# Hybrid RWKV-7 and HGRN2 block on 8 cores: mixing of three tiles per span instead of two, with the triangular inverse on four quarters of TensorE's array

**Profiler page.** The page is one execution under the profiler, slowest core; times in us unless marked ns, Lnnn a source line. Parts: engine busy times, 40 slices in busy tenths (PEclk is TensorE's granted clock), DMA queues, the critical chain, the costliest instruction groups (busy, mean ns, idle before and its releaser), DMA issues. The chain is left out here.

```text
span 1228.7 us, 29074 instructions; the slowest of 8 cores (1216.0 to 1228.7 us)
## 1 busy us (share of the span) xinstructions
PE 1112.7 (91%) x12200; PEld 873.7 (71%) x12200; DVE 762.8 (62%) x1065; ACT 591.3 (48%) x1052; POOL 288.5 (23%) x326
## 2 busy tenths in 40 slices
PE   1999778999989999998999999898779977999997
PEld 0677556777767777776677777688778766888885
DVE  4677866568587666857767576475544646344553
ACT  3566645555545555555554555444223435433442
POOL 7232312235222233432224133121122210000000
PEclk9999979999999999998999999999889989999999
DMA  5545545334344442523434342463450248554420
GB/s 129 144 125 149 139 121 165 104 88 113 113 104 132 137 117 71 150 71 104 121 87 113 98 128 71 111 165 108 92 154 37 73 139 238 205 205 167 172 109 35
DMA packets 222161, 150.55 MB, mean 123 GB/s; under 512 B 29008, under 2 KB 212816, under 8 KB 222032
## 3 DMA queue, kind: packets, MB, share of 16 engines
q1 hardware_dynamic: 222032, 148.69, 42.8%
HBM read 120.22 MB, written 28.44 MB: 121 GB/s over the span
## 5 line engine op out<-in xcount | busy, mean ns | idle before, releaser
L73 PE MATMUL r_bank<-rows_hi,r_w_hi 128*128 128x512 f32 (+2 forms) x648 | 273.9, 423 | 22.0 <-DVE rows_lo L68 11.1
L75 PE MATMUL r_bank<-rows_hi,r_w_lo 128*128 128x512 f32 (+2 forms) x648 | 245.7, 379 | 0.0
L74 PE MATMUL r_bank<-rows_lo,r_w_hi 128*128 128x512 f32 (+2 forms) x648 | 245.6, 379 | 0.0
L73 PEld LDWEIGHTS r_bank<-rows_hi,r_w_hi 128*128 128x128 f32 x648 | 123.5, 191 | 79.4 <-issue 53.3
L68 DVE TENSOR_TENSOR r_w_lo<-rows_raw,r_w_hi 128x1024 fp32r<-128x1024 f32 x81 | 113.4, 1400 | 95.9 <-ACT r_w_hi L63 95.8
L1686 POOL TENSOR_TENSOR r_bl<-r_at,lm 128x512 f32<-128x512 f32 x80 | 119.1, 1489 | 131.7 <-PE r_bank L628 68.5
L75 PEld LDWEIGHTS r_bank<-rows_hi,r_w_lo 128*128 128x128 f32 x648 | 123.6, 191 | 24.1
L74 PEld LDWEIGHTS r_bank<-rows_lo,r_w_hi 128*128 128x128 f32 x648 | 124.0, 191 | 19.7 <-issue 4.5
L628 PEld LDWEIGHTS r_bank<-r_ts,r_bl 64*64 64x64 f32 x2560 | 84.5, 135 | 36.3 <-issue 25.7
L628 PE MATMUL r_bank<-r_ts,r_bl 64*64 64x64 f32 x2560 | 98.3, 223 | 10.9 <-DVE r_ts L1290 4.8
L967 ACT ACTIVATE r_ys<-r_bank 128x256 f32<-128x256 f32 x160 | 58.8, 382 | 91.6 <-PE r_bank L628 88.8
(11 more groups left out here) (266 smaller groups left out, 2098.1 us busy)
## 6 DMA issues: line engine op xcount, KB each, us to landing
rows_raw<-in_w_in_dram SPq DMA_DIRECT2D x81, 512.0 KB, 5.0
f_up_raw<-in_ffn_w_dram SPq DMA_DIRECT2D x22, 1024.0 KB, 8.0
channels<-in_x_t_dram SPq DMA_DIRECT2D x16, 512.0 KB, 8.8
s_rw<-r_out_bk SPq DMA_DIRECT2D x16, 512.0 KB, 3.9
r_hg_ch<-s_hg SPq DMA_DIRECT2D x16, 512.0 KB, 5.3
rows_raw<-in_ffn_w_dram SPq DMA_DIRECT2D x6, 1024.0 KB, 10.4
f_dn_raw<-in_ffn_w_dram SPq DMA_DIRECT2D x5, 1024.0 KB, 11.0
s_rw<-r_out_v SPq DMA_DIRECT2D x16, 256.0 KB, 2.6
```

Source lines behind the costliest of these rows:

```text
L73: eng.matmul(out, lhs[0], rhs[0], start=first, stop=False)
L74: eng.matmul(out, lhs[0], rhs[1], start=False, stop=False)
L75: return eng.matmul(out, lhs[1], rhs[0], start=False, stop=last)
```

**Starting point.**

- time, median of 2 runs: 1229.36 us (1227.74 to 1230.97)
- the profiled execution's own time: 1230.41 us
- its span, slowest core (range of cores): 1228.7 us (1216.0 to 1228.7)
- TensorE busy in the span: 1112.7 us (91%)
- VectorE busy: 762.8 us (62%)
- ScalarE busy: 591.3 us (48%)
- GpSimd busy: 288.5 us (23%)
- DMA, mean over the span: 123 GB/s
- granted TensorE clock of the 8 cores: 0.967 to 0.976

**Computes.**

```python
def step(S, inp):                      # RWKV-7, per head of 64
    r_t, w_t, k_t, v_t, kk_t, a_t = inp
    sa = jnp.einsum('bhvk,bhk->bhv', S, -kk_t)
    S = S * w_t[:, :, None, :] + sa[..., None] * (kk_t * a_t)[:, :, None, :] \
        + v_t[..., None] * k_t[:, :, None, :]
    return S, jnp.einsum('bhvk,bhk->bhv', S, r_t)
...
def step(S, inp):                      # HGRN2, per head of 128, over chunks of 64 tokens
    dec, u = inp
    return dec[..., None] * S + u, S
...
h = rmsnorm(x, norm1_w[l])
proj = h @ w_in[l]                     # 1024 x 3840
q, f_logit, i, g = jnp.split(proj[..., :HG_COLS], 4, axis=-1)
o_hg = hgrn2_mixer(q, f_logit, i, g, lbs[l], hg_norm_w[l])
o_rw = rwkv7_mixer(proj[..., HG_COLS:], ...)
x = x + jnp.concatenate([o_hg, o_rw], axis=-1) @ w_out[l]
h = rmsnorm(x, norm2_w[l])
x = x + (jax.nn.silu(h @ ffn_w1[l]) * (h @ ffn_w3[l])) @ ffn_w2[l]
return rmsnorm(x, final_norm_w)
```

**Modification.** Span `n` now holds the state update of tile `n`, levels 8, 16 and 32 of tile `n + 1` with its transposes, and scores and levels 2 and 4 of tile `n + 2`. `LEAD` is one larger, so all projection steps come one span earlier against mixing, and there is one more span. Buffers that live longer are doubled or tripled, levels 8 to 32 have PSUM banks of their own (2 and 3, shared with the transposes), the state product shares bank 4 with the residual (`RU`), and the HGRN2 transposes share bank 7 with the projection's small matmuls. The loads of a tile's keys come a span earlier, those of `v` have a semaphore of their own. In the levels, group `g = 1` is kept in swapped halves of the partitions, and the matmuls of both groups are issued alternately, so that consecutive ones use different row and column halves of the array; `z32` alone stays on the diagonal for both. VectorE's transpose of group 1 becomes two of 64 partitions. The start matrix comes from predicated copies onto a unit matrix instead of a multiply and an add, and the copy of the scores carries the sign. The filler matmuls (`keep_warm`) of the last spans are gone. The core of the diff:

```diff
--- before.py
+++ after.py
...
-    LEAD = BT + 1
+    LEAD = BT + 2
...
-    WARMERS = {"y2": 12}
-    MIX_SLOTS = "turn r0 turn1 u0 sc0 n0 sc1 r1 y2 u1 z2 n1 y4 z4 y8 z8 y16 z16 y32 z32".split()
+    STEADY = "turn r0 sc0 turn1 u0 y8 n0 sc1 z8 y2 r1 y16 z2 u1 z16 y4 n1 y32 z4 z32".split()
+    FULL = "turn r0 turn1 u0 y8 sc0 n0 z8 r1 y16 u1 z16 h2 n1 y32 g0 z32 g1 g2 g3 g4 g5 g6 g7".split()
+
+    def mix_slots(n):
+        return FULL if n >= FIRST else STEADY
 
     def slots(n):
 
         ps = project_slots(n + LEAD)
-        count = len(MIX_SLOTS) if n + LEAD < STEPS else len(MIX_SLOTS) - 3
-        for i, name in enumerate(MIX_SLOTS):
+        names = mix_slots(n)
+        count = len(names) if n + LEAD < STEPS else len(names) - 3
+        for i, name in enumerate(names):
             yield name, ps[len(ps) * i // count:len(ps) * (i + 1) // count]
...
-        al = [sb(f"al{i}", [P, U, P]) for i in range(2)]
-        bk_ch, v_ch, hg_ch = sb("bk_ch", [P, U, 2, P]), sb("v_ch", [P, U, P]), sb("hg_ch", [P, U, 2, P])
+        al = [sb(f"al{i}", [P, U, P]) for i in range(3)]
+        bk_ch = [sb(f"bk_ch{i}", [P, U, 2, P]) for i in range(2)]
+        v_ch, hg_ch = sb("v_ch", [P, U, P]), sb("hg_ch", [P, U, 2, P])
         bk = [sb(f"bk{i}", [P, 2, W]) for i in range(2)]
         uv = [sb(f"uv{i}", [P, 2, U, 2, 64]) for i in range(2)]
-        sc = [sb(f"sc{i}", [P, 2, U, 64]) for i in range(2)]
+        sc = [sb(f"sc{i}", [P, 2, U, 64]) for i in range(3)]
         pf = [sb(f"pf{i}", [P, H, 64]) for i in range(2)]
-        at = sb("at", [P, H, 64])
+        at = [sb(f"at{i}", [P, H, 64]) for i in range(2)]
         bl = [sb(f"bl{i}", [P, H, 64]) for i in range(2)]
-        pb = sb("pb", [P, H, 64])
-        ts, pst, ys = sb("ts", [P, H, 64]), sb("pst", [P, H, 64]), sb("ys", [P, H, 64])
+        pb = [sb(f"pb{i}", [P, H, 64]) for i in range(2)]
+        ts = [sb(f"ts{i}", [P, H, 64]) for i in range(2)]
+        ys = [sb(f"ys{i}", [P, H, 64]) for i in range(2)]
+        unit = sb("unit", [P, H, 64])
...
             def load_a(n):
 
                 sp.wait_ge(st_rw, (n // BT + 1) * UNITS * 48)
-                sp.wait_ge(APE.sem, APE.at(n - 1, "sc1"))
-                sp.wait_ge(BPE.sem, BPE.at(n - 2, "r1"))
+                sp.wait_ge(BPE.sem, BPE.at(n - 3, "r1"))
                 rw = S["rw"][n].rearrange("p (u k) t -> p u k t", k=6)
-                sp.dma_start(al[n % 2][:, :, :], rw[:, :, 0]).then_inc(ldA, 16)
-                sp.dma_start(bk_ch[ROWS[1], :, :, :], rw[ROWS[1], :, 2:4]).then_inc(ldA, 16)
+                sp.wait_ge(TPE.sem, TPE.at(n - 2, "bk1"))
+                sp.dma_start(al[n % 3][:, :, :], rw[:, :, 0]).then_inc(ldA[n % 2], 16)
+                keys = bk_ch[n % 2]
+                sp.dma_start(keys[ROWS[1], :, :, :], rw[ROWS[1], :, 2:4]).then_inc(ldA[n % 2], 16)
                 for k in range(2):
-                    sp.dma_start(bk_ch[ROWS[0], :, :, ROWS[1 - k]], rw[ROWS[0], :, 2:4, ROWS[k]]).then_inc(ldA, 16)
-                sp.dma_start(v_ch[:, :, :], rw[:, :, 4]).then_inc(ldA, 16)
+                    sp.dma_start(keys[ROWS[0], :, :, ROWS[1 - k]], rw[ROWS[0], :, 2:4, ROWS[k]]).then_inc(ldA[n % 2], 16)
                 if is_own(n):
-                    if n > FIRST:
-                        sp.wait_ge(OAPE.sem, OAPE.at(o(n) - 1, "bonus"))
-                    else:
+                    if n == FIRST:
                         project_over(sp)
-                    sp.dma_start(rho[n % 2], rw[:, :, 1]).then_inc(ldO, 16)
-                    sp.dma_start(rk_ch, rw[:, :, 5]).then_inc(ldO, 16)
+                    sp.dma_start(rho[n % 2], rw[:, :, 1]).then_inc(ldO[n % 2], 16)
 
                     if n == FIRST:
                         sp.dma_start(g2[:, :], A["rw_g2"]).then_inc(loaded_o, 16)
                         for dst, src in ((lnw, A["rw_ln_w"]), (lnb, A["rw_ln_b"])):
                             sp.dma_start(dst[:, :], src.partition_broadcast(P)).then_inc(loaded_o, 16)
+
+            def load_v(n):
+                sp.wait_ge(TPE.sem, TPE.at(n - 1, "v"))
+                rw = S["rw"][n].rearrange("p (u k) t -> p u k t", k=6)
+                sp.dma_start(v_ch[:, :, :], rw[:, :, 4]).then_inc(ldV, 16)
+                if is_own(n):
+                    if n > FIRST:
+                        sp.wait_ge(OAPE.sem, OAPE.at(o(n) - 1, "bonus"))
+                    sp.dma_start(rk_ch, rw[:, :, 5]).then_inc(ldK, 16)
...
             def A_turn(n):
-                pe.wait_ge(ldA, 80 * (n + 1))
-                if is_own(n):
-                    pe.wait_ge(ldO, 32 * (o(n) + 1))
-                for b, src, name in ((0, v_ch, "v"), (1, bk_ch[:, :, 0], "bk0")):
-
-                    pe.wait_ge(GDVE[b].sem, GDVE[b].at(n - 1, "pfin"))
+                pe.wait_ge(ldV, 16 * (n + 1))
+                for g, src, name in ((0, v_ch, "v"), (1, bk_ch[n % 2][:, :, 0], "bk0")):
+
+                    pe.wait_ge(CDVE[g].sem, CDVE[g].at(n - 1, "pfin"))
                     for u in range(U):
-                        last = pe.transpose(b4[b][:, u], src[:, u], ident[:, :])
-                    last.then_inc(APE.sem, APE.one(name))
+                        last = pe.transpose(b4[TURN + g][:, u], src[:, u], ident[:, :])
+                    last.then_inc(TPE.sem, TPE.one(name))
...
-            def A_scores(n, s, c):
+            def A_scores(n, c):
                 if c == 0:
-                    pe.wait_ge(AACT.sem, AACT.at(n, "bk0"))
-                    pe.wait_ge(ADVE.sem, ADVE.at(n, "bk1"))
+                    pe.wait_ge(ldA[n % 2], 64 * (n // 2 + 1))
                     if is_own(n):
-                        pe.wait_ge(OADVE.sem, OADVE.at(o(n), "bon"))
+                        pe.wait_ge(ldO[n % 2], 16)
+                    for g in range(2):
+                        pe.wait_ge(GDVE[g].sem, GDVE[g].at(n - 1, "T4"))
...
             def A_y(n, l):
-                i = LEVELS.index(l)
-                pe.wait_ge(APOOL.sem, APOOL.at(n, f"b{l}"))
+                pe.wait_ge(inv_pool(l).sem, inv_pool(l).at(n, f"b{l}"))
+                if l == 8:
+                    pe.wait_ge(TDVE.sem, TDVE.at(n, "bk1"))
+                    pe.wait_ge(TACT.sem, TACT.at(n, "bk0"))
+                    if is_own(n):
+                        pe.wait_ge(OADVE.sem, OADVE.at(o(n), "bv"))
+                if l == 2:
+                    pe.wait_ge(ADVE.sem, ADVE.at(n, "t"))
+                else:
+                    for g in range(2):
+                        pe.wait_ge(inv_dve(g, l // 2).sem, inv_dve(g, l // 2).at(n, f"T{l // 2}"))
+                below, t = bl[is_late(l)], ts[n % 2]
+                for u in range(U):
+                    for q in range(2):
+                        for g in range(2):
+                            last = mm(ybank(l, g)[ROWS[q ^ g], u], below[ROWS[q], g * U + u], t[ROWS[q], g * U + u])
+                            if u == U - 1 and q == 1:
+                                last.then_inc(inv_pe(g, l).sem, inv_pe(g, l).one(f"y{l}"))
+
+            def A_z(n, l):
                 for g in range(2):
-                    if i == 0:
+                    pe.wait_ge(inv_act(g, l).sem, inv_act(g, l).at(n, f"Y{l}"))
+                    if l == 2:
                         pe.wait_ge(ADVE.sem, ADVE.at(n, "t"))
                     else:
-                        pe.wait_ge(GDVE[g].sem, GDVE[g].at(n, f"T{LEVELS[i - 1]}"))
-                    for u in range(U):
-                        for r in ROWS:
-                            last = mm(ybank[g][r, u], bl[(i + 1) % 2][r, g * U + u], ts[r, g * U + u])
-                    last.then_inc(GPE[g].sem, GPE[g].one(f"y{l}"))
-
-            def A_z(n, l):
-                for g in range(2):
-                    pe.wait_ge(GACTS[g].sem, GACTS[g].at(n, f"Y{l}"))
-                    if l == 2:
-                        pe.wait_ge(ADVE.sem, ADVE.at(n, "Pi"))
-                        turned, other = pst, ys
-                    elif l == 32:
-                        pe.wait_ge(GDVE[g].sem, GDVE[g].at(n, "pst"))
-                        turned, other = ys, pst
-                    else:
-                        pe.wait_ge(GDVE[g].sem, GDVE[g].at(n, f"P{l // 2}"))
-                        turned, other = pb, ys
-                    for u in range(U):
-                        for r in ROWS:
-                            last = mm(zbank[g][r, u], turned[r, g * U + u], other[r, g * U + u])
-                    last.then_inc(GPE[g].sem, GPE[g].one(f"z{l}"))
+                        pe.wait_ge(inv_dve(g, l // 2).sem, inv_dve(g, l // 2).at(n, f"P{l // 2}"))
+                y, turned = ys[is_late(l)], unit if l == 2 else pb[n % 2]
+                for u in range(U):
+                    for q in range(2):
+                        for g in range(2):
+                            at_ = ROWS[q ^ g], g * U + u
+                            if l == 32:
+                                last = mm(zbank(l, g)[ROWS[q ^ g], u], y[at_], turned[at_])
+                            else:
```

(150 more changed lines are left out.)

236 lines of the change are left out of this document (119 added, 117 removed).

**Outcome.** Slower: a run takes 5.7% more time than it did.

| | before | after |
|---|---|---|
| time, median | 1230.47 us (1227.74 to 1239.29, 10 runs) | 1300.68 us (1296.21 to 1355.2, 11 runs) |
| ratio to before, 95% interval | | 1.0567 (1.0531 to 1.0603) |
| the profiled execution's own time | 1230.41 us | 1297.68 us |
| its span, slowest core | 1228.7 us | 1296.0 us |
| TensorE busy | 1112.7 us | 1071.9 us |

What follows compares the result with a forecast made beforehand. The prediction took TensorE to bound the kernel while projection and mixing run together. Its sum was 1229 - 55 (matmuls on four quarters) - 15 (tail) + 8 (new stalls) = 1167 us, range 1130 to 1208 us.

Steps and rivals of the forecast that it cites:

- New stalls in the steady spans give back 8 us: Spans with projection and mixing together: new waits there were expected to cost 8 us of the gains.
- what shortens TensorE's own work shortens the span: Projection and mixing together: TensorE, busy 153.57 of 160 us, bounds the kernel, so less TensorE work means shorter spans.
- The strongest rival of the forecast: One fixed order for three tiles: TensorE waits 4 to 5 us more per span, time near 1235 us; no separate chance.
- The quarters: Inverse's 64x64 matmuls on all four array quarters: 4.3 us less a tile, 69 us for 16, 55 us kept.
- The price of VectorE: Inverse levels and start: one more transposed half on VectorE, 0.45 us in each of four levels and the start.
- the 20% not kept: Share of the 69 us matmul saving given up for VectorE's transposed halves and new waits from shared banks.
- The tail: Last spans: earlier own-tile loads, five fillers gone, chain cut in two, one more mixing span alone; net 15 us less.

**Why the prediction was wrong.**

The forecast was 1167 us, from 1229: 55 us less through four-quarter matmuls, 15 us less in the tail, 8 us given back to new stalls. Measured were 1300.68 us, slower by 5.7%. The rate of the quarters was read rightly from the matmuls. Two steps failed. The first is "New stalls in the steady spans give back 8 us": TensorE's idle time in the ten steady spans alone grew by 73.7 us (14.9 to 88.6), and two misplaced slots in the engines' lists account for 76 us of the whole time. The second is that what shortens TensorE's own work shortens the span: with both slots mended the kernel still took 1224.35 us, 57 more than forecast. Its ten steady spans had 34 us less of TensorE work than before and were 6.6 us shorter; the rest went into waits, most of them for VectorE and ScalarE.

**Main cause: one load in the sync engine's list.** The load of the keys three tiles ahead waits for `r1` of the current span (TensorE's second residual product), and the change put it in slot `n0`, four slots before `r1`, with the next weight load of the projection behind it. The sync engine then issued nothing from 442.4 to 458.6 us of a span that began at 432.1; ScalarE then waited 6.83 us for the weights, and VectorE 9.28 us for ScalarE. ScalarE's waits for weights were 71 us in the execution, and 7.8 us before the change. With that load moved to slot `r1`, one word, and all else as changed, the kernel took 1249.59 us: 51 of the 70 us, and the ten steady spans took 527.8 us in place of 579.5. The prediction spoke of loads only in the tail, and there as a gain. It sought new stalls on VectorE and on the bank of the small matmuls, and no term asked what the sync engine's list does to the weights, though a wait in an in-order list holds up whatever is behind it.

**Second cause: what VectorE does last in a span.** Level 4 of tile `n + 2` (additions and three transposes, 2.1 us) stood ahead of the last subtraction of the inverse of tile `n + 1`, and the next tile's transposes on TensorE need the bank which that reads. With `z32` ahead of `z4` as well, TensorE's wait for that subtraction (`r_pf`) fell from 13.0 to 0.6 us in 160 and the kernel took 1224.35 us, another 25 us, and 0.4% less than the kernel before. Together the two misplaced slots are worth 76 us, more than the whole loss. The strongest rival of the forecast, TensorE waiting 4 to 5 us more in each of 16 spans and the time ending near 1235 us, named the right kind of thing and not its size: it was 7.4 us in each of the ten steady spans (88.6 less 14.9 us).

**The quarters, 69 us for 16 tiles of which 80% were taken as kept: the rate was right, the keeping was not.** The rate read from the scores held: in the levels of the inverse the matmul records of the y products fell from 38 to 23 ns, those of the z products of levels 4 to 16 from 36 to 24 ns. This agrees with the Trainium skill, TensorEngine Tiling (Array Packing), section Tiling Modes, by which different tiles of the array can load and multiply in parallel. But put alone into the kernel before, the four-quarter inverse made it slower, 1252.86 us, ratio 1.0184 (1.0144 to 1.0224). TensorE was busy 35 us less in the ten steady spans and idle 43 us more. With the same VectorE work but the matmuls issued on two quarters, group by group, the kernel took 1246.16 us and the ten spans 12.7 us more than before: VectorE's additional 30 us there are the larger price. With the whole change and both slots mended, TensorE's idle time in the ten spans was 42 us in place of 15; it stood 18.2 us for VectorE's transposes and 13.3 us for ScalarE's copies. TensorE was 97% busy before the change (503 of 518 us); such a share says who is busy, and not how much shorter the span gets when that engine gets faster. Whether the quarters would pay without the additional VectorE work was not tried.

**The price of VectorE was taken as part of the 20% not kept.** The prediction named one more transposed half, 0.45 us, in each of four levels and the start, and allowed 14 us for it and for shared banks together. Put into the kernel before, this work kept VectorE busy for 30 us more in the ten spans alone, 3.0 us a tile, and cost more than the quarters gave; in the changed kernel it was 17 us. A transpose of 64 partitions took 0.44 us, as long as one of 128. The three transposes of a level also start 0.46 us apart, without overlap, while in the kernel before an addition started 0.37 us after the start of a transpose of 0.45 us. With this agrees the Trainium skill, VectorE: DVE Perf Modes, section Two Vector instructions with no wait between them: one whose operands start in other quadrants (groups of 32 partitions) than its predecessor's starts only when the earlier ones have finished.

**The clock was no term of the sum.** With TensorE waiting, the granted clock of the ten spans was 0.91 in place of 0.99, and its busy time fell by 12 us there and not by the 43 us of the quarters' rate. The missing 31 us stand in matmuls whose number and size the change left alone: those of the three projection products took 15 us more there, and the scores, the residual's products and the HGRN2 transposes 16 us more. With the keys' load moved the clock was 0.96 again. With the quarter order undone in the changed kernel the time was 1308.39 us, ratio 1.0618 (1.0594 to 1.0641), against 1.0567: longer matmuls filled waiting time.

**The tail.** The forecast had 15 us less. Without the ten steady spans, the rest up to the output projection took 9.8 us more (33.0 more ahead of span 0, 45.3 less up to mixing alone, 22.1 more in mixing alone). The 7.04 us wait for the first own tile's loads is gone, but by the view of waits TensorE stands once for 10.2 us ahead of an own product, while ScalarE waits 19.0 us for a weight load behind a load of keys, and once for 7.1 us on the HGRN2 load. Mixing alone has four spans, at clocks of 0.80 and 0.84 in place of 0.93. The changed kernel with its fillers was not tried; in the kernel before with the four-quarter inverse alone, which kept the fillers, the clock of mixing alone was 0.82, against 0.93 before and 0.91 with the same work issued on two quarters, so it fell there with the fillers in place.

**What to carry to other kernels.**

When loads move in the list of an engine that works in order, write down beside each wait in which slot its event happens: a wait whose event comes later than its own slot holds every load behind it, also those of another stage. An engine at 97% is worth speeding up only as far as the next chain lets it: here with 34 us less of TensorE work in ten spans they got 6.6 us shorter, and in the old pipeline cheaper matmuls bought with VectorE work cost 1.8%. In a pipeline of several tiles, what frees a bank or ends a dependence for the next span goes ahead of work that nobody needs yet.

**What the runs showed of the hardware.**

- 64x64 float32 matmuls whose neighbours use all four quarters of the array came every 22 to 24 ns (a record). Where the whole inverse alternated between the same two quarters it was 36 to 38 ns, and where one group used two quarters and the next group the other two, 31 to 35 ns.
- The granted clock was lower where TensorE waited more: with the same work on all engines but other issue orders, the eight cores had 0.964 to 0.975 (TensorE busy 1098.2 us) and 0.940 to 0.959 (busy 1059.6 us).
- A VectorE transpose of 64 partitions and 256 columns took 0.44 us, one of 128 partitions and 256 columns 0.44 us.
